# Streaming eight sampled rows behind the prompt's tokens in the channel-major projection slabs

## The chip, the core and the metric

The kernel runs on one core of one Trainium2 chip. The metric is device time in microseconds (us). The core's engines are TensorE (PE; its weight loads are shown apart as PEld), VectorE (DVE), ScalarE (ACT), GpSimd (POOL) and SyncE (SP), which only issues transfers. Matrix products read SBUF and write PSUM, which has eight banks of 512 float32 columns in each of its 128 partitions.

## The reference, cut to what matters

One layer of a hybrid decoder: normalise the input, project it with one large matrix, then dilated attention and a state-space scan, and one output projection. The change touches only the projection of 2048 prompt tokens and 8 sampled tokens (one new token of each of eight sequences):

```
h = rmsnorm(x, norm_w)                # (2048 + 8) x 1024
proj = h @ w_in                       # columns q | k | v | g | z | xbc | dt
g, xbc, dt                            # 1024, 1536 and 16 columns: used channel by channel
xc = silu(conv4(xbc) + conv_b)        # a convolution over four neighbouring tokens
```

The sampled rows of g, xbc and dt go to later stages, and so do the last three raw xbc rows of the prompt.

## The kernel before, in words

The program has four stages with a barrier between them: `project`, `attend`, `scan_a`, `finish`. All that changes lies in the second half of `project` (from line 325).

**Operands.** The normalised input lies in SBUF transposed, as `hT_hi` and `hT_lo`, each 128 x 8 x 2056: eight blocks of 128 input features by 2048 tokens, and the eight sampled rows behind them in columns 2048 to 2055. Weights come in slabs of 256 columns, split into `w_hi` and `w_lo`, two buffers deep. `product` (lines 116 to 122) makes one output tile from 24 matmuls: for each of eight feature blocks hi x hi, hi x lo, lo x hi.

**Token-major slabs** (14 of them: q, k, z and half of v; lines 493 to 508). The stationary operand is 128 tokens of `hT`, the moving one 256 weight columns. After 16 tiles, `sample_rows` (474 to 479) makes the sampled rows: the stationary operand is the eight sampled columns of `hT`, the moving one again 256 weight columns, the output 8 x 256 in `bank_s`.

**Channel-major slabs** (10 of 256 channels: four of g, six of xbc; lines 515 to 526; then a last one of 16 channels for dt, 528 to 534). A tile is 128 channels. The stationary operand is 128 weight columns, the moving one 512 tokens; four groups of 512 tokens fill the four `banks`, 24 matmuls each. After the two tiles of a slab comes `sample_rows`, as in the token-major slabs, and ACT copies the 8 x 256 result to `stage_s` (`sample_out`, 541 to 544), from which SP stores it to `proj_s` in runs of 256 neighbouring elements (`sample_store`, 743 to 746).

**Order.** Each engine runs its own list and waits on semaphores. `mm_done` counts the finished groups. `bank_free` counts the groups that ACT has taken out; it starts at 4 (`RING`, line 538), and PE waits for it ahead of each group, here of the channel-major slabs:

```
pe.wait_ge(bank_free, ALL_TOK - NORM + (2 * j + b) * CPER + m + 1)
```

At the first of these groups the count is the constant plus 4, so group i (counted from 0 over all channel-major tiles) starts once groups 0 to i - 4 have been taken out.

*The g tiles* (ACT lines 599 to 608): per tile ACT issues eight transfers that sort v (`sort_v1`), waits until the tile before has been stored from `xc` to `gT` (`xc_stored`), and then takes the groups through Silu into `xc`, whose columns are ordered by residue within each 512 tokens. SP stores `xc` to `gT` once all groups are taken (line 823). SP's first store of `gT` stands behind three stores that spread the bias table (line 741).

*The xbc tiles* (ACT 612 to 623, DVE 709 to 717, SP 825 to 833): ACT copies the groups into `xc_in`; DVE convolves all 2048 tokens in four instructions from `xc_in` into `xc` (lines 713 and 716); ACT applies Silu to `xc` (line 622); SP stores it to `xcT`. ACT copies no group of the next tile before DVE has done this tile (`conv_sum`), and in its list the Silu of this tile stands ahead of those copies.

*POOL* splits slab s + 2 into `w_hi` and `w_lo` (lines 418 and 421) and issues the load of slab s + 4 when PE has finished slab s, which it learns from the sampled rows' semaphore `s_done` (lines 455 to 470).

Of the kernel before, what the change touches and what calls it, by code (L numbers as in the profile page):

```python
# [90 lines left out]
def project(nc, io, scr):  # L91
# [9 lines left out]
    with ExitStack() as outer:  # L101
# [223 lines left out]
        with ExitStack() as ctx:  # L325
# [12 lines left out]
            sums_s, mean_s, root_s = (sb(ctx, f"{n}_s", [P, 2]) for n in ("sums", "mean", "root"))  # L338
            cached_s = sb(ctx, "cached_s", [P, len(DILATIONS), P])
            banks = [ctx.enter_context(nc.psum_tensor(f"bank{r}", [P, 512], F32)) for r in range(RING)]  # L340
            bank_s = ctx.enter_context(nc.psum_tensor("bank_s", [P, SLAB], F32))
            tables = [ctx.enter_context(nc.psum_tensor(f"tab{p}", [P, 512], F32)) for p in range(3)]
            relb = sb(ctx, "relb", [BUCKETS + 1, H])
            xc_in = sb(ctx, "xc_in", [P, TAPS - 1 + SEQ])
# [46 lines left out]
            tiles_by_residue = lambda ap: ap.rearrange("p (t i r) -> p t r i", r=16, i=8)  # L391
            residues_by_tile = lambda ap: ap.rearrange("p (t r i) -> p t r i", r=16, i=8)
            v_sorted = sem("v_sorted")
            block = ctx.enter_context(nc.Block())

            TOK_SLABS = G0 // SLAB - 2
            CH_SLABS = (DT0 - G0) // SLAB
            PER = TILES
            GROUPS = SEQ // 512
            CPER = 2 * GROUPS  # L400
            ALL_TOK = TOK_SLABS * PER
            NORM = 2 * D // SLAB * PER
# [7 lines left out]
            def _(pool):  # L410
                def load(s, b, width=SLAB):
                    load_columns(pool, s * SLAB, b, width)
# [39 lines left out]
                pool.wait_ge(qs_mean, 1)  # L452
                pool.tensor_tensor(root_s[:, :], mean_s[:, :], mhalf[:, 0:2], ALU.pow).then_inc(qs_root, 1)
                last = N_SLABS // 2 - 2
                with pool.Fori(first // 2, last) as j:
                    for b in range(2):
                        pool.wait_ge(s_done, 2 * j + b + 1)
                        pool.wait_ge(w_loaded[b], 16 * (j + 3))
                        split(2 * j + b + 2, b)
                        load(2 * j + b + 4, b)  # L460
                for b in range(2):
                    s = 2 * last + b
                    pool.wait_ge(s_done, s + 1)
                    pool.wait_ge(w_loaded[b], 16 * (last + 3))
                    split(s + 2, b)
                    if b == 0:
                        load(N_SLABS, 0, H)
                pool.wait_ge(s_done, N_SLABS - 1)
                pool.wait_ge(w_loaded[0], 16 * (N_SLABS // 2 + 2))
                split(N_SLABS, 0, H)  # L470

# [1 line left out]
            def _(pe):  # L473
# [38 lines left out]
                pe.wait_ge(qk_split, 2 * QK_GROUPS)  # L512
                for p in range(3):
                    pe.matmul(tables[p][0:H, 0:SHIFTS], relb[:, :], bucket_of[:, p, :], start=True, stop=True).then_inc(tab_made, 1)
                with pe.Fori(0, CH_SLABS // 2) as j:
                    for b in range(2):
                        s = TOK_SLABS + 2 * j + b
                        pe.wait_ge(w_split, KT * (s + 1))
                        for m in range(CPER):
                            c, g = m // GROUPS, m % GROUPS  # L520
                            pe.wait_ge(bank_free, ALL_TOK - NORM + (2 * j + b) * CPER + m + 1)
                            product(pe, banks[m % RING][:, :],
                                    lambda k: w_hi[:, b, k, c * P:(c + 1) * P], lambda k: w_lo[:, b, k, c * P:(c + 1) * P],
                                    lambda k: hT_hi[:, k, g * 512:(g + 1) * 512],
                                    lambda k: hT_lo[:, k, g * 512:(g + 1) * 512]).then_inc(mm_done, 1)
                        sample_rows(s, b).then_inc(s_done, 1)

                pe.wait_ge(w_split, KT * (N_SLABS + 1))
                for g in range(GROUPS):
                    pe.wait_ge(bank_free, ALL - NORM + g + 1)  # L530
                    product(pe, banks[g % RING][0:H, :], lambda k: w_hi[:, 0, k, 0:H], lambda k: w_lo[:, 0, k, 0:H],
                            lambda k: hT_hi[:, k, g * 512:(g + 1) * 512],
                            lambda k: hT_lo[:, k, g * 512:(g + 1) * 512]).then_inc(mm_done, 1)
                sample_rows(N_SLABS, 0, H).then_inc(s_done, 1)

            @block.scalar
            def _(act):
# [39 lines left out]
                with act.Fori(12, 14) as s:  # L577
# [5 lines left out]
                            act.copy(stage[:, r, :], banks[r][:, 0:SLAB]).then_inc(bank_free, 1)  # L583
                    sample_out(s)

                def sort_v1(g, j):

                    src = io["v_out"][bass.ds(512 * g + P * j, P), :].rearrange("(i a c) n -> c a i n", i=8, a=4)
                    for c in range(4):
                        act.dma_start(scr["v_r1"][bass.ds(512 * g + P * c + 32 * j, 32), :].rearrange("(a i) n -> a i n", a=4),  # L590
                                      src[c]).then_inc(v_sorted, 16)
# [7 lines left out]
                with act.Fori(0, D // SLAB) as s:  # L599
                    for c in range(2):  # L600
                        for j in range(2 * c, 2 * c + 2):
                            sort_v1(s, j)
                        act.wait_ge(xc_stored, 16 * (2 * s + c + 1))
                        for g in range(GROUPS):
                            n = ALL_TOK + s * CPER + c * GROUPS + g
                            act.wait_ge(mm_done, n + 1)
                            act.activation(residues(xc[:, g * 512:(g + 1) * 512]), by_residue(banks[g][:, :]), ACTF.Silu).then_inc(bank_free, 1)
                    sample_out(TOK_SLABS + s)

                for t in range(TILES):  # L610
                    sort_v0(t)
                with act.Fori(0, CONV // SLAB) as s:
                    for c in range(2):
                        m = 2 * s + c
                        act.wait_ge(raw_stored, 16 * (m + 1))
                        act.wait_ge(conv_sum, m + 1)
                        for g in range(GROUPS):
                            n = ALL_TOK + G_TILES * GROUPS + m * GROUPS + g
                            act.wait_ge(mm_done, n + 1)
                            act.copy(xc_in[:, TAPS - 1 + g * 512:TAPS - 1 + (g + 1) * 512], banks[g][:, :]).then_inc(bank_free, 1)  # L620
                        act.wait_ge(conv_sum, m + 2)
                        act.activation(xc[:, :], xc[:, :], ACTF.Silu).then_inc(conv_act, 1)
                    sample_out(TOK_SLABS + D // SLAB + s)
                act.wait_ge(xc_stored, 16 * (G_TILES + CONV // P + 1))
                for g in range(GROUPS):
                    act.wait_ge(mm_done, ALL + g + 1)
                    act.copy(xc[0:H, g * 512:(g + 1) * 512], banks[g][0:H, :]).then_inc(bank_free, 1)
                sample_out(N_SLABS, H)
                act.wait_ge(v_sorted, 16 * (4 * TILES + TILES))

            @block.vector
# [88 lines left out]
            def _(sp):  # L720
                for r in range(RING):
                    sp.sem_inc(stored[r], 16)
                sp.sem_inc(s_stored, 16)
                sp.sem_inc(xc_stored, 16)
                sp.sem_inc(raw_stored, 16)
                sp.dma_start(qkw[:, 0, :], rows_of(io["q_norm_w"], P)).then_inc(small_loaded, 16)
# [16 lines left out]
                def sample_store(s, ahead, width=SLAB):  # L743

                    sp.wait_ge(s_free, s + 2)
                    sp.dma_start(scr["proj_s"][:, bass.ds(s * SLAB + ahead, width)], stage_s[0:NB, 0:width]).then_inc(s_stored, 16)


                def store_qk(u):
                    kind, slab, quad = u // (QK_GROUPS // 2), u // 4 % 4, u % 4  # L750
# [69 lines left out]
                with sp.Fori(0, D // SLAB) as s:  # L820
                    for c in range(2):
                        sp.wait_ge(bank_free, RING + ALL_TOK - NORM + (2 * s + c + 1) * GROUPS)
                        sp.dma_start(scr["gT"][bass.ds((2 * s + c) * P, P), :], xc[:, :]).then_inc(xc_stored, 16)
                    sample_store(TOK_SLABS + s, 2 * SLAB)
                with sp.Fori(0, CONV // SLAB) as s:
                    for c in range(2):
                        m = 2 * s + c
                        sp.wait_ge(bank_free, RING + ALL_TOK - NORM + (G_TILES + m + 1) * GROUPS)
                        sp.dma_start(io["conv_p"][bass.ds(m * P, P), :], xc_in[:, SEQ:SEQ + TAPS - 1],
                                     allow_slow_non_contiguous=True).then_inc(raw_stored, 16)  # L830
                        sp.wait_ge(conv_act, m + 1)
                        sp.dma_start(scr["xcT"][bass.ds(m * P, P), :], xc[:, :]).then_inc(xc_stored, 16)
                    sample_store(TOK_SLABS + D // SLAB + s, 2 * SLAB)
                sp.wait_ge(bank_free, RING + ALL - NORM + GROUPS)
                sp.dma_start(scr["dtT"], xc[0:H, :]).then_inc(xc_stored, 16)
                sample_store(N_SLABS, 2 * SLAB, H)

                for r in range(RING):
                    sp.wait_ge(stored[r], 16 * ((TOK_SLABS - QK_SLABS) * PER // RING + 1))
                sp.wait_ge(xc_stored, 16 * (G_TILES + CONV // P + 2))  # L840
                sp.wait_ge(raw_stored, 16 * (CONV // P + 1))
                sp.wait_ge(s_stored, 16 * (N_SLABS + 2))
                sp.wait_ge(tab_spread, 48)
                sp.wait_ge(cached_stored, 16)

# [1828 lines left out]
```

## Time and profile before

| | us |
|---|---|
| median of 3 runs (2732.67, 2741.34, 2739.96) | 2739.96 |
| the profiled execution, own time | 2732.23 |
| its span from first to last instruction | 2730.6 |
| PE busy in it | 2565.3 (94%) |
| DVE busy | 1242.1 (45%) |
| ACT busy | 1001.2 (37%) |
| POOL busy | 838.6 (31%) |

The channel-major slabs lie between about 853 us and 1351 us of this span. Times in rows are in us from the span's start unless they say ns. A matmul's shown duration holds its way through the array, and matmuls overlap, so the cost of one in a stream is read from the distance between starts or between the ends of groups.

### The profile page before, as it was taken

The numbers are of one execution on the slowest core, as the hardware profiler recorded it, in microseconds if no ns is written. First come the engines' busy times: TensorE is split into PE (matmuls) and PEld (weight loads), VectorE is DVE, ScalarE is ACT, GpSimd is POOL, SyncE is SP. The second block draws the span as 40 slices with busy tenths as digits, with TensorE's granted clock in tenths as the row PEclk, the third lists the DMA queues.
The fourth block names the chain that finished last, engine by engine and source line by source line (L and its number), as shares of the span: only waits on it lengthen the run. The fifth ranks groups of instructions, "written<-read, shape, count | busy, mean of one in ns | idle before, by whom it ended". The sixth has DMA issues, their size and how long they took to land. (4 is left out here: it accounts for less than half of the span.)

```text
span 2730.6 us, 44433 instructions
## 1 busy us (share of the span) xinstructions
PE 2565.3 (94%) x16598; PEld 2252.0 (82%) x16598; DVE 1242.1 (45%) x3382; ACT 1001.2 (37%) x2053; POOL 838.6 (31%) x666
## 2 busy tenths in 40 slices
PE   7999999999999999999779999999955999978999
PEld 7999999999998888888569999999854888866675
DVE  3345545444300001544257777777625666644421
ACT  3322222222211111111148888888634554422000
POOL 1055555522121211312012433333331444433510
PEclk9999999999999999999989999999976999998999
DMA  5233444566324335211264656665436666547751
GB/s 167 89 81 93 124 120 140 147 177 207 113 74 138 123 118 183 77 47 46 82 184 136 186 161 184 181 181 167 107 82 210 206 189 209 187 145 255 288 184 56
DMA packets 203328, 399.09 MB, mean 146 GB/s; under 512 B 60963, under 2 KB 120531, under 8 KB 189268
## 3 DMA queue, kind: packets, MB, share of 16 engines
q1 hardware_dynamic: 159220, 229.77, 28.0%
q0 software_dynamic: 38160, 145.83, 16.3%
q10 hardware_dynamic: 5760, 20.97, 2.2%
q8 instruction: 120, 1.97, 0.3%
q14 instruction: 68, 0.56, 0.1%
HBM read 276.72 MB, written 141.93 MB: 153 GB/s over the span
## 5 line engine op out<-in xcount | busy, mean ns | idle before, releaser
L119 PE MATMUL bank<-w_hi,hT_hi 128*128 128x256 f32 x1792 | 507.0, 283 | 5.5 <-POOLq L430 2.8
L121 PE MATMUL bank<-w_hi,hT_lo 128*128 128x256 f32 x1792 | 503.8, 281 | 0.0
L120 PE MATMUL bank<-w_lo,hT_hi 128*128 128x256 f32 x1792 | 502.3, 280 | 0.0
L119 PEld LDWEIGHTS bank<-w_hi,hT_hi 128*128 128x128 f32 x1792 | 337.7, 188 | 6.3 <-POOLq L430 3.1
L121 PEld LDWEIGHTS bank<-w_hi,hT_lo 128*128 128x128 f32 x1792 | 338.1, 189 | 0.0
L120 PEld LDWEIGHTS bank<-w_lo,hT_hi 128*128 128x128 f32 x1792 | 337.6, 188 | 0.0
L1279 PE MATMUL obank<-turned_p,v_in 128*128 128x128 f32 (+1 forms) x1632 | 316.4, 327 | 15.4 <-ACT turned_p L1446 14.4
L1408 ACT ACTIVATE score<-score,ntop_sb 128x256 f32<-128x256 f32 (+1 forms) x768 | 290.3, 457 | 32.3 <-DMA ntop_t<-ntop 32.3
L1279 PEld LDWEIGHTS obank<-turned_p,v_in 128*128 128x128 f32 x1632 | 253.8, 193 | 31.9 <-ACT turned_p L1446 15.6
L418 POOL TENSOR_TENSOR w_hi<-w_raw,zero 128x256 fp32r<-128x256 f32 (+1 forms) x80 | 101.1, 1264 | 544.9 <-PE bank_s L121 288.8
L119 PE MATMUL bank<-hT_hi,w_hi 128*128 128x512 f32 (+1 forms) x672 | 265.9, 396 | 0.0
L121 PE MATMUL bank<-hT_hi,w_lo 128*128 128x512 f32 (+1 forms) x672 | 265.7, 395 | 0.0
L120 PE MATMUL bank<-hT_lo,w_hi 128*128 128x512 f32 (+1 forms) x672 | 264.1, 393 | 0.0
L1327 DVE CUSTOM_DVE_ANT_0 score<-front,bias_sb 128x256 f32<-128x256 f32 (+1 forms) x768 | 247.0, 363 | 10.9 <-issue 9.7
L435 POOL TENSOR_TENSOR rsq<-msq,mhalf 128x4 f32<-128x4 f32 x128 | 129.8, 1014 | 184.4 <-DVE msq L649 184.1
L1263 PE MATMUL back<-ident_a,score 128*128 128x128 f32 x1200 | 184.7, 274 | 0.2 <-ACT score L1408 0.2
L713 DVE TENSOR_SCALAR xc<-xc_in,cw,cb 128x2048 f32<-128x2048 f32 x12 | 16.2, 1346 | 345.8 <-ACT xc_in L620 345.8
L1236 PE MATMUL front<-k_hi,q_r 128*128 128x256 f32 x480 | 148.5, 330 | 9.5 <-DVE top L1327 7.7
L1263 PEld LDWEIGHTS back<-ident_a,score 128*128 128x128 f32 x1200 | 147.0, 143 | 11.7 <-ACT score L1408 0.3
L121 PEld LDWEIGHTS bank<-hT_hi,w_lo 128*128 128x128 f32 (+1 forms) x672 | 123.3, 183 | 33.4
L120 PEld LDWEIGHTS bank<-hT_lo,w_hi 128*128 128x128 f32 (+1 forms) x672 | 123.2, 183 | 32.9
L119 PEld LDWEIGHTS bank<-hT_hi,w_hi 128*128 128x128 f32 (+1 forms) x672 | 123.1, 183 | 32.5 <-issue 0.6
(337 smaller groups left out, 5245.0 us busy)
## 6 DMA issues: line engine op xcount, KB each, us to landing
qk<-xc_in SPq DMA_DIRECT2D x64, 512.0 KB, 5.0
w_raw<-w_in POOLq DMA_DIRECT2D x26, 1024.0 KB, 7.7
q_st<-qk POOLq DMA_DIRECT2D x16, 1024.0 KB, 5.3
k_hi<-qk POOLq DMA_DIRECT2D x16, 1024.0 KB, 7.0
k_lo<-qk POOLq DMA_DIRECT2D x16, 1024.0 KB, 9.5
v_in<-v_r POOLq DMA_DIRECT2D x16, 1024.0 KB, 7.9
cum_all<-cum SPq DMA_DIRECT2D x16, 1024.0 KB, 9.5
xcT<-xc SPq DMA_DIRECT2D x12, 1024.0 KB, 3.9
```

The costliest lines, as they stand in the source:

```text
L119: pe.matmul(out, lhs_hi(k), rhs_hi(k), start=k == 0, stop=False)
L120: pe.matmul(out, lhs_hi(k), rhs_lo(k), start=False, stop=False)
L121: last = pe.matmul(out, lhs_lo(k), rhs_hi(k), start=False, stop=k == KT - 1)
L418: pool.tensor_tensor(w_hi[:, b, ks, 0:width], w_raw[:, b, ks, 0:width], with_axes(zero[:, :], [[0, n], [0, width]]), ALU.add).then_inc(w_h ...
L435: pool.tensor_tensor(rsq[:, n % 2, :], msq[:, n % 2, :], mhalf[:, :], ALU.pow).then_inc(q_root, 1)
L713: dve.tensor_scalar(xc[:, :], xc_in[:, 0:SEQ], w[:, 0:1], cb[:, bass.ds(m, 1)], ALU.mult, ALU.add).then_inc(conv_step, 1)
L1236: pe.matmul(out, lhs, with_axes(k_hi[:, b, 0:1], axes, first), start=True, stop=False)
L1263: last = pe.transpose(back[g % 2][:, n * P:(n + 1) * P], score[:, b, at:at + P], ident[:, :])
L1279: last = pe.matmul(obank[m["bank"]][:, m["col"]:m["col"] + m["n"]], v_in[:, p, (P + 1) * m["v"][1] + P * b:(P + 1) * m["v"][1] + P * b + P ...
L1327: last = dve.tensor_tensor_reduce(out=score[:, b, at:at + w], in0=front[place_at % 2][:, 2 * P * s + skip:2 * P * s + skip + w], in1=bias[ ...
L1408: act.activation(score[:, b, at:at + w], score[:, b, at:at + w], ACTF.Exp, bias=ntop[:, b, n:n + 1]).then_inc(exp_done, 1)
```

## The change

In the channel-major slabs and in the dt slab, `sample_rows` is gone. The 2056 columns of `hT` are cut into five groups in place of four: four of 416 columns and one of 392, whose last eight are the sampled rows. `bank_s` grows to a whole bank of PSUM and is the fifth bank. ACT takes five groups per tile (in the g tiles eight pieces, since `xc` is ordered within blocks of 512 tokens), and ahead of the fifth it copies the eight sampled columns, 128 channels x 8, to a new tile `stage_t`, for which it waits until the store before has landed (`t_stored`). SP stores `stage_t` transposed, 1024 elements one by one, 20 times, and 16 x 8 at the end. POOL waits for `mm_done` in place of `s_done`. `RING`, and with it the starting count of `bank_free`, stays 4; `GROUPS` becomes 5. Before the first channel-major group PE waits once until the last token-major rows in `bank_s` have been taken.

```
-            bank_s = ctx.enter_context(nc.psum_tensor("bank_s", [P, SLAB], F32))
+            bank_s = ctx.enter_context(nc.psum_tensor("bank_s", [P, 512], F32))
+            five = banks + [bank_s]
+            stage_t = sb(ctx, "stage_t", [P, NB])
...
-            GROUPS = SEQ // 512
+            SPANS = [(416 * g, 416) for g in range(4)] + [(1664, SEQ - 1664 + NB)]
+            GROUPS = len(SPANS)
...
+                with pool.Fori(TOK_SLABS // 2, last) as j:
+                    for b in range(2):
+                        pool.wait_ge(mm_done, ALL_TOK + (2 * j + b + 1 - TOK_SLABS) * CPER)
...
+                pe.wait_ge(s_free, TOK_SLABS + 1)
                 with pe.Fori(0, CH_SLABS // 2) as j:
...
                             pe.wait_ge(bank_free, ALL_TOK - NORM + (2 * j + b) * CPER + m + 1)
-                            product(pe, banks[m % RING][:, :],
+                            at, n = SPANS[g]
+                            product(pe, five[g][:, 0:n],
...
-                                    lambda k: hT_hi[:, k, g * 512:(g + 1) * 512],
-                                    lambda k: hT_lo[:, k, g * 512:(g + 1) * 512]).then_inc(mm_done, 1)
-                        sample_rows(s, b).then_inc(s_done, 1)
+                                    lambda k: hT_hi[:, k, at:at + n], lambda k: hT_lo[:, k, at:at + n]).then_inc(mm_done, 1)
...
+                def samples_out(u, rows=P):
+
+                    act.wait_ge(t_stored, 16 * (u + 1))
+                    act.copy(stage_t[0:rows, :], bank_s[0:rows, SPANS[-1][1] - NB:SPANS[-1][1]]).then_inc(t_ready, 1)
...
+                            if g == GROUPS - 1:
+                                samples_out(2 * s + c)
+                            for quad, a, b, at in pieces(g):
+                                last = act.activation(residues(xc[:, quad * 512:(quad + 1) * 512])[:, :, a // 16:b // 16],
+                                                      by_residue(five[g][:, at:at + b - a]), ACTF.Silu)
+                            last.then_inc(bank_free, 1)
...
+                            if g == GROUPS - 1:
+                                samples_out(G_TILES + m)
+                            at, n = SPANS[g][0], min(SPANS[g][1], SEQ - SPANS[g][0])
+                            act.copy(xc_in[:, TAPS - 1 + at:TAPS - 1 + at + n], five[g][:, 0:n]).then_inc(bank_free, 1)
...
+                def store_samples(u, rows=P):
+
+                    sp.wait_ge(t_ready, u + 1)
+                    sp.dma_start(scr["proj_s"][:, bass.ds(G0 + u * P, rows)].rearrange("n p -> p n"), stage_t[0:rows, :],
+                                 allow_slow_non_contiguous=True).then_inc(t_stored, 16)
```

SP issues `store_samples` right after the `gT` store of a g tile, and in an xbc tile between the small `conv_p` store and the wait for the tile's Silu.

## Rows read from the trace of the kernel before

**Rows 1.** Engine totals of the page: busy us, share, instructions.
```profile
PE 2565.3 (94%) x16598; PEld 2252.0 (82%) x16598; DVE 1242.1 (45%) x3382; ACT 1001.2 (37%) x2053; POOL 838.6 (31%) x666
```

**Rows 2.** Stretches: us, busy per engine (instructions), PE clock, DMA share, GB/s.
```profile
650.00:750.00 100.00, 100.00 (x848) 98.60 (x847) 38.31 (x24) 23.80 (x44) 19.84 (x6) 1.00 0.48 142
905.00:945.00 40.00, 40.00 (x174) 32.31 (x173) 0.00 (x0) 4.19 (x7) 5.38 (x2) 1.00 0.27 102
```

**Rows 3.** Timeline of ACT in the g tiles: start, us, instruction, [idle before].
```profile
870.19 0.60 ACT L607 ACTIVATE xc<-bank 128x512 f32<-128x512 f32 x1 [4.98 <-PE bank L121]
875.77 0.60 ACT L607 ACTIVATE xc<-bank 128x512 f32<-128x512 f32 x1 [4.98 <-PE bank L121]
897.48 2.07 ACT L607 ACTIVATE xc<-bank 128x512 f32<-128x512 f32 x4 [21.11 <-DMA gT<-xc]
...
923.21 0.60 ACT L607 ACTIVATE xc<-bank 128x512 f32<-128x512 f32 x1 [4.98 <-PE bank L121]
...
970.65 0.60 ACT L607 ACTIVATE xc<-bank 128x512 f32<-128x512 f32 x1 [4.98 <-PE bank L121]
```

**Rows 4.** Weight loads of the token-major tiles, by line and form: busy us, mean ns.
```profile
L121 PEld LDWEIGHTS bank<-w_hi,hT_lo 128*128 128x128 f32 x1792 | 338.1, 189 | 0.0
```

**Rows 5.** The stores of gT: issue on SP (ns min/median/max), landing us min/median/max.
```profile
L823 SPq DMA_DIRECT2D gT<-xc x8: 332/340/10795, 876.6 to 1041.2; - x8
...
DMA to landing us min/median/max: 3.8/5.2/20.8
```

**Rows 6.** PE's waits in the two halves of project: us, times, longest; clock.
```profile
PE bank L119 <- POOLq L430: 2.8, 1, 2.8
PE bank L119 <- ACT stage L574: 2.6, 1, 2.6
...
136.00:146.00 10.00, 7.18 (x62) 6.02 (x60) 2.42 (x3) 2.54 (x3) 1.06 (x3) 1.00 0.16 43
571.30:574.60 3.30, 3.30 (x15) 3.30 (x16) 0.00 (x0) 0.73 (x3) 0.00 (x0) 0.50 1.04 351
```

**Rows 7.** Timeline of ACT around the end of an xbc slab.
```profile
1087.86 0.59 ACT L620 COPY xc_in<-bank 128x512 f32<-128x512 f32 x1 [5.00 <-PE bank L121]
1104.74 1.92 ACT L622 ACTIVATE xc<-xc 128x2048 f32<-128x2048 f32 x1 [16.29 <-DVE xc L716]
1106.56 0.34 ACT L544 COPY stage_s<-bank_s 8x256 f32<-8x256 f32 x1
1106.81 1.53 ACT L620 COPY xc_in<-bank 128x512 f32<-128x512 f32 x3
```

**Rows 8.** Timeline of DVE and POOL there, and of each by itself.
```profile
1088.62 1.35 DVE L713 TENSOR_SCALAR xc<-xc_in,cw,cb 128x2048 f32<-128x2048 f32 x1 [13.47 <-ACT xc_in L620]
1090.12 14.59 DVE L716 SCALAR_TENSOR_TENSOR xc<-xc_in,cw,xc 128x2048 f32<-128x2048 f32 x3
1115.22 7.35 DVE L716 SCALAR_TENSOR_TENSOR xc<-xc_in,cw,xc 128x2048 f32<-128x2048 f32 x3
...
1043.33 3.59 POOL L418 TENSOR_TENSOR w_hi<-w_raw,zero 128x2048 fp32r<-128x2048 f32 x1 [37.42 <-issue]
1047.07 4.61 POOL L421 TENSOR_TENSOR w_lo<-w_raw,w_hi 128x2048 fp32r<-128x2048 f32 x1
1090.88 5.05 POOL L418 TENSOR_TENSOR w_hi<-w_raw,zero 128x2048 fp32r<-128x2048 f32 x1 [37.64 <-PE bank_s L121]
1096.07 6.49 POOL L421 TENSOR_TENSOR w_lo<-w_raw,w_hi 128x2048 fp32r<-128x2048 f32 x1
```

**Rows 9.** Transfers of small runs: conv_b (1536 single elements), conv_p (128 runs of three).
```profile
L731 SPq DMA_DIRECT2D cb<-conv_b x1: 1906/1906/1906, 146.5 to 146.5; - x1
DMA to landing us min/median/max: 5.6/5.6/5.6
...
DMA to landing us min/median/max: 1.9/2.2/9.2
```

**Rows 10.** SP at the end of project.
```profile
1350.71 0.33 SPq L835 DMA_DIRECT2D dtT<-xc  x1
1351.10 0.31 SPq L746 DMA_DIRECT2D proj_s<-stage_s  x1
```

More of the change, by code:

```diff
@@ L393, in project @@
             v_sorted = sem("v_sorted")
+            t_ready, t_stored = sem("t_ready"), sem("t_stored")
             block = ctx.enter_context(nc.Block())
@@ L454, in _ @@
                 last = N_SLABS // 2 - 2
-                with pool.Fori(first // 2, last) as j:
+                with pool.Fori(first // 2, TOK_SLABS // 2) as j:
                     for b in range(2):
@@ L460, in _ @@
                         load(2 * j + b + 4, b)
+                with pool.Fori(TOK_SLABS // 2, last) as j:
+                    for b in range(2):
+                        pool.wait_ge(mm_done, ALL_TOK + (2 * j + b + 1 - TOK_SLABS) * CPER)
+                        pool.wait_ge(w_loaded[b], 16 * (j + 3))
+                        split(2 * j + b + 2, b)
+                        load(2 * j + b + 4, b)
                 for b in range(2):
                     s = 2 * last + b
-                    pool.wait_ge(s_done, s + 1)
+                    pool.wait_ge(mm_done, ALL_TOK + (s + 1 - TOK_SLABS) * CPER)
                     pool.wait_ge(w_loaded[b], 16 * (last + 3))
@@ L467, in _ @@
                         load(N_SLABS, 0, H)
-                pool.wait_ge(s_done, N_SLABS - 1)
+                pool.wait_ge(mm_done, ALL_TOK + (N_SLABS - 1 - TOK_SLABS) * CPER)
                 pool.wait_ge(w_loaded[0], 16 * (N_SLABS // 2 + 2))
@@ L530, in _ @@
                     pe.wait_ge(bank_free, ALL - NORM + g + 1)
[L531 to L534, printed above, removed]
+                    at, n = SPANS[g]
+                    product(pe, five[g][0:H, 0:n], lambda k: w_hi[:, 0, k, 0:H], lambda k: w_lo[:, 0, k, 0:H],
+                            lambda k: hT_hi[:, k, at:at + n], lambda k: hT_lo[:, k, at:at + n]).then_inc(mm_done, 1)
             @block.scalar
@@ L584, in _, with pieces @@
                     sample_out(s)
+                def samples_out(u, rows=P):
+                    act.wait_ge(t_stored, 16 * (u + 1))
+                    act.copy(stage_t[0:rows, :], bank_s[0:rows, SPANS[-1][1] - NB:SPANS[-1][1]]).then_inc(t_ready, 1)
+                def pieces(g):
+                    at, n = SPANS[g][0], min(SPANS[g][1], SEQ - SPANS[g][0])
+                    out, t = [], at
+                    while t < at + n:
+                        end = min(at + n, (t // 512 + 1) * 512)
+                        out.append((t // 512, t % 512, end - t // 512 * 512, t - at))
+                        t = end
+                    return out
                 def sort_v1(g, j):
@@ L606, in _ @@
                             act.wait_ge(mm_done, n + 1)
-                            act.activation(residues(xc[:, g * 512:(g + 1) * 512]), by_residue(banks[g][:, :]), ACTF.Silu).then_inc(bank_free, 1)
-                    sample_out(TOK_SLABS + s)
+                            if g == GROUPS - 1:
[4 more added lines that the diff above has]
+                            last.then_inc(bank_free, 1)
                 for t in range(TILES):
@@ L619, in _ @@
                             act.wait_ge(mm_done, n + 1)
-                            act.copy(xc_in[:, TAPS - 1 + g * 512:TAPS - 1 + (g + 1) * 512], banks[g][:, :]).then_inc(bank_free, 1)
+                            if g == GROUPS - 1:
+                                samples_out(G_TILES + m)
+                            at, n = SPANS[g][0], min(SPANS[g][1], SEQ - SPANS[g][0])
+                            act.copy(xc_in[:, TAPS - 1 + at:TAPS - 1 + at + n], five[g][:, 0:n]).then_inc(bank_free, 1)
                         act.wait_ge(conv_sum, m + 2)
                         act.activation(xc[:, :], xc[:, :], ACTF.Silu).then_inc(conv_act, 1)
-                    sample_out(TOK_SLABS + D // SLAB + s)
                 act.wait_ge(xc_stored, 16 * (G_TILES + CONV // P + 1))
@@ L626, in _ @@
                     act.wait_ge(mm_done, ALL + g + 1)
-                    act.copy(xc[0:H, g * 512:(g + 1) * 512], banks[g][0:H, :]).then_inc(bank_free, 1)
-                sample_out(N_SLABS, H)
+                    if g == GROUPS - 1:
+                        samples_out(G_TILES + CONV // P, H)
+                    at, n = SPANS[g][0], min(SPANS[g][1], SEQ - SPANS[g][0])
+                    act.copy(xc[0:H, at:at + n], five[g][0:H, 0:n]).then_inc(bank_free, 1)
                 act.wait_ge(v_sorted, 16 * (4 * TILES + TILES))
@@ L723, in _ @@
                 sp.sem_inc(s_stored, 16)
+                sp.sem_inc(t_stored, 16)
                 sp.sem_inc(xc_stored, 16)
@@ L823, in _ @@
                         sp.dma_start(scr["gT"][bass.ds((2 * s + c) * P, P), :], xc[:, :]).then_inc(xc_stored, 16)
-                    sample_store(TOK_SLABS + s, 2 * SLAB)
+                        store_samples(2 * s + c)
                 with sp.Fori(0, CONV // SLAB) as s:
@@ L830, in _ @@
                                      allow_slow_non_contiguous=True).then_inc(raw_stored, 16)
+                        store_samples(G_TILES + m)
                         sp.wait_ge(conv_act, m + 1)
                         sp.dma_start(scr["xcT"][bass.ds(m * P, P), :], xc[:, :]).then_inc(xc_stored, 16)
-                    sample_store(TOK_SLABS + D // SLAB + s, 2 * SLAB)
                 sp.wait_ge(bank_free, RING + ALL - NORM + GROUPS)
                 sp.dma_start(scr["dtT"], xc[0:H, :]).then_inc(xc_stored, 16)
-                sample_store(N_SLABS, 2 * SLAB, H)
+                store_samples(G_TILES + CONV // P, H)
                 for r in range(RING):
@@ L841, in _ @@
                 sp.wait_ge(raw_stored, 16 * (CONV // P + 1))
-                sp.wait_ge(s_stored, 16 * (N_SLABS + 2))
+                sp.wait_ge(s_stored, 16 * (TOK_SLABS + 1))
+                sp.wait_ge(t_stored, 16 * (G_TILES + CONV // P + 2))
                 sp.wait_ge(tab_spread, 48)
```

## The prediction

> **What bounds the kernel now.** I read the engine totals first: PE is busy 94% of the span [rows 1]. In the part that changes, the stretches show it without a gap: 40.00 of 40.00 us busy at a granted clock of 1.00, full speed, 2.4 GHz [rows 2]. The list of PE's waits names two in this line's stages, 2.8 and 2.6 us, both long before the channel-major slabs [rows 6]; between 853 and 1351 us it has none. So the length of this stage is the sum of PE's matmuls, and ACT, DVE, POOL and the queues count only where the change makes PE wait for them.
>
> **The price of a matmul.** ACT takes each group as PE finishes it, so two takings give a group's time: 875.77 - 870.19 = 5.58 us for 24 matmuls of 512 columns, 232.5 ns each [rows 3]. The same moment of two neighbouring slabs is 970.65 - 923.21 = 47.44 us apart [rows 3]; less eight groups (44.64) this leaves 2.80 us for `sample_rows`, 116.7 ns for each of its 24 matmuls of 256 columns. In the token-major stage 848 matmuls of 256 columns with 128-column weights fill 100 us: 117.9 ns [rows 2]. So the eight sampled rows cost as much as 128 would. A weight load there lasts 189 ns, longer than that distance, and holds nobody up [rows 4]; so the loads do not bound 416 columns either.
>
> No row has 416 or 392 columns. The straight line through 117.9 ns at 256 and 232.5 at 512 gives 0.448 ns per column and 3.3 ns besides: 189.5 and 178.8 ns. I take it, as both ends carry 128-column weights. Bounds: in proportion to columns (454 ps each) 188.9 and 178.0; or, if all that 512 columns cost above 512 cycles at 2.4 GHz (213.3 ns) were a fixed 19.2 ns, 192.5 and 182.5.
>
> **PE's sum.** After: a tile is 4 x 24 x 189.5 + 24 x 178.8 ns = 22.48 us, a slab 44.97. Before: 47.44. Ten slabs save 10 x 2.47 = **24.7 us** (bounds 17.1 and 26.2). The dt slab's groups grow from 4 x 5.58 = 22.32 to 22.48 us, while its small sampled rows ran beside ACT's last copy: **+0.2 us**.
>
> **Five banks, but a count of four.** The starting count of `bank_free` stays 4, so a group still starts only when the group four ahead of it has been taken out. Before, group i reused the bank of i - 4, which was one tile back. Now the fifth group of a tile waits until the *first group of the same tile* has been taken: PE wants that 4 x 4.55 = 18.19 us after the tile's start. Before, the same taking was needed only at the next tile's start, 22.32 us on, and after a slab 2.8 us later still. So whatever delays ACT's first taking by more than 18.2 us now stops PE. Two rows come so late.
>
> *The first g tiles.* ACT's first taking of the second tile stands at 897.48, held by the landing of `gT`'s first store, which took 20.8 us where the median is 5.2 [rows 3, 5]. That store stands behind the bias spreading, which does not change. PE's first tile begins at 875.77 - 22.32 - 0.2 (ACT starts about 0.2 behind PE) = 853.25; the fifth group of the second tile is due at 853.25 + 22.48 + 18.19 = 893.9, and its permission comes at 897.48 + 0.5 (Silu of 416 columns, scaled from 0.60) + 0.1 = 898.1: **+4.1 us**, once. After 2.6 us of idle PE got half the clock for 3.3 us [rows 6]; after 2.8 us near 140 it did not. I add **+1.7 us** (3.3 at half speed), bounds 0 and 3.4.
>
> *The xbc tiles during a split.* When a slab ends, POOL's split runs beside the convolution of its second tile, and DVE's three steps take 14.59 us where they take 7.35 alone; POOL's two take 5.05 and 6.49 where they take 3.59 and 4.61 alone [rows 8]. The last group of that tile is taken at E = 1087.86, the Silu starts at E + 16.88 (four such rows, the last at 1247.05), and ACT is free for the next tile's first group at 1106.56 = E + 18.70 (the sampled copy there is gone) [rows 7]. That copy takes 0.5: permission at E + 19.3. PE started the next tile at E - 0.2 and wants it at E + 18.0. I take **1.3 us** for each of the four full-sized splits beside an xbc tile: **+5.2 us**. Below: if the shared work ends earlier, 0. Above: POOL now starts 2.8 us earlier, ahead of DVE's first step; if that step waits too, 2 each. These are short stalls, below both gaps of [rows 6], so I add no clock. In the other xbc tiles the chain is 7.24 us shorter and ends well before 18 us.
>
> The Trainium skill has a rule for this pair (SBUF — State Buffer, Who interferes with whom): VectorE and GpSimd share a port pair, and whichever issues first holds it for its whole instruction. The rows agree: POOL's 5.05 is its free 3.5 behind the rest of DVE's running step. By that rule, with POOL first, the convolution would end about 0.2 us later than before, 1.5 us of stall per split and 0.8 us more in all.
>
> **What is hidden.** ACT has four more Silu pieces per g tile and a sampled copy; a g tile needs under 5 us of ACT in 22. POOL's new wait lets its split start earlier, 45 us before it is needed. PE's one wait for `bank_s` is covered by the bias-table products. SP issues 21 transfers of single elements in place of 11 of long runs. The nearest row is `conv_b`: 1536 single elements, 1.9 us on SP, 5.6 us to land; three-element runs land in 2.2 [rows 9]. So 1024 land in some 4 to 6 us. Behind the store on SP stand only a wait that ends some 10 us later and the next tile's store; behind ACT's new wait for `t_stored` stands the fifth taking, a whole tile (22 us) after the store was issued. Cost 0; were the cover gone, see the slow rival. At the end the sampled store still stands right behind `dtT` [rows 10]; a few tenths either way.
>
> **Sum.** -24.7 + 0.2 + 4.1 + 1.7 + 5.2 = -13.5 us. The profiled execution took 2732.23 us (span 2730.6), 0.28% under the median 2739.96; so 2718.7 for it, and by the same ratio **2726 us** against the median. A measurement of this kernel can tell about 0.3%, 8 us, from no change.
>
> **The rivals.**
> *No stall (17%).* The landing of `gT` comes earlier or the shared work of POOL and DVE ends by E + 15.5 (if only DVE's steps with two inputs meet POOL). Then only the matmuls speak: -24.5, 2715. For it: ACT's slack is missed by just 1.3 us. Against it: the four waits of 16.3 us are alike, and the 20.8 us landing has a cause that stays.
> *A cost per matmul (20%).* A group of 416 costs nearer the fixed-cost bound, or the half clock follows several stalls. Gain 17.1, less 11 to 17: between -6 and 0, 2734 to 2740. Against it: 256 columns cost just over half of 512.
> *Slower: the single-element store (8%).* Each `stage_t` must land before the next tile's samples are copied. If a landing takes L, tiles cannot follow faster than about L + 0.5; this decides once L passes 23 us, and at L = 25 the 20 tiles cost 20 x (25.5 - 23.72) = +36 us, 2776. For it: `gT` landed after 20.8 us once. Against it: 5.6 us for 1536 elements [rows 9]. The Trainium skill (DMA: Bandwidth & Descriptors, Rules for kernel authors) says a non-contiguous last dimension lowers to one descriptor per element and should be rearranged; no row here shows such a store to HBM.
>
> **How the numbers follow.** My forecast, -13.5, between -8 and -19, gets 55%. With no stall it makes 72% for faster; the second rival is the 20% for within 0.3%; the third is the 8% for slower. The range reaches from the no-stall case at the proportional bound (2714) to the end of the second rival (2740).
>
> **What would show it.** Right: groups of 4.55 and 4.29 us; a PE wait of about 4 us near 894 us on ACT's Silu and four of 1 to 2 us on ACT's copies, all at fifth groups; `project` ending 13 us earlier; later stages as before. Wrong: no such waits; groups above 4.6 us; ACT waiting for `stage_t`'s store in every tile; or PE at half clock in this stage for more than 4 us.

## The result, and the profile after

The changed kernel takes 2767.86 us (median of four runs, 2760.36 to 2777.48); the kernel before took 2739.8 beside it. The ratio is 1.0108, 95% interval [1.0081, 1.0134]: **slower by 28 us**, where 13.5 us less was forecast. The profiled execution took 2765.66 us, its span is 2763.6, 33.0 more than before.

Engine totals of the page, as in [rows 1]:

```profile
PE 2548.3 (92%) x16838; PEld 2323.1 (84%) x16838; DVE 1234.7 (45%) x3382; ACT 1000.8 (36%) x2108; POOL 826.1 (30%) x666
```

PE is busy 17.0 us *less* than before, with 240 matmuls more; the time went into gaps. The list of waits of all engines between 845 and 1420 us (us in total, times, longest):

```profile
ACT xc L634 <- DMA gT<-xc: 133.8, 7, 32.3
ACT stage_t L598 <- DMA proj_s<-stage_t: 38.2, 5, 10.2
...
PE bank_s L119 <- ACT xc L634: 26.5, 6, 15.3
...
ACT xc_in L651 <- issue: 21.5, 1, 21.5
...
PE bank_s L119 <- ACT xc_in L651: 11.9, 5, 9.0
```

PE stands for 26.5 + 11.9 = 38.4 us, always at `bank_s`, the fifth group. Behind 26.5 of them stands ACT's Silu of the g tiles (L634), which itself waits for the landing of `gT`. Next the two kinds of store by their lines, `gT` (L862, answering [rows 5]) and the single elements (L785, which [rows 9] were to bound): issue on SP in ns, then issue to landing in us.

```profile
L862 SPq DMA_DIRECT2D gT<-xc x8: 332/332/11057, 881.1 to 1075.3; - x8
...
DMA to landing us min/median/max: 7.7/16.7/32.0
...
L785 SPq DMA_DIRECT2D proj_s<-stage_t x21: 382/383/3372, 892.3 to 1377.7; - x21
...
DMA to landing us min/median/max: 4.4/13.9/32.7
```

`gT` lands after 16.7 us where it took 5.2. The new store, 4 KB, lands after 13.9 us where I had estimated 4 to 6. How this reaches PE is in ACT's timeline of the g tiles and the first xbc tile, answering [rows 3]:

```profile
880.39 0.50 ACT L634 ACTIVATE xc<-bank_s 128x384 f32<-128x384 f32 x1
...
913.15 1.94 ACT L634 ACTIVATE xc<-bank 128x416 f32<-128x416 f32 x7 [32.26 <-DMA gT<-xc]
...
972.11 0.17 ACT L598 COPY stage_t<-bank_s 128x8 f32<-128x8 f32 x1 [7.63 <-DMA proj_s<-stage_t]
...
987.57 1.93 ACT L634 ACTIVATE xc<-bank 128x416 f32<-128x416 f32 x7 [14.90 <-DMA gT<-xc]
...
1074.60 0.17 ACT L598 COPY stage_t<-bank_s 128x8 f32<-128x8 f32 x1 [7.69 <-DMA proj_s<-stage_t]
...
1074.78 21.59 ACTq L618 DMA_DIRECT2D v_r<-v_out  x16
1096.71 1.73 ACT L651 COPY xc_in<-bank 128x416 f32<-128x416 f32 x4 [21.55 <-issue]
1108.62 0.17 ACT L598 COPY stage_t<-bank_s 128x8 f32<-128x8 f32 x1 [10.17 <-DMA proj_s<-stage_t]
```

ACT is done with the first g tile at 880.9 and can touch `xc` again only at 913.15; PE had stopped at 898.4, in front of the second tile's fifth group. Later the 16 sorts of v take ACT 21.59 us to issue, and PE stops again. Before, they took 11.69:

```profile
1043.45 11.69 ACTq L594 DMA_DIRECT2D v_r<-v_out  x16
```

A second path runs through the wait for the store itself. In the fourth, sixth and eighth g tile (972.11, 1023.71 and 1074.60) ACT stands 7.6 to 7.7 us in front of `stage_t` until the store before has landed (28.4, 28.1 and 27.9 us after its issue). By PE's timeline the fifth group had been finished 4.5 us earlier each time. The `gT` store or the sorts of v behind it start that much later, and PE's next stops are 2.3, 1.9 and 9.0 us long. The clock follows the gaps, as the stretches show (busy per engine, then the granted PE clock, DMA share, GB/s), answering [rows 2, 6]:

```profile
898.40:903.70 5.30, 0.04 (x1) 0.00 (x0) 0.00 (x0) 0.00 (x0) 0.00 (x0) 1.00 0.37 11
903.70:917.30 13.60, 3.57 (x11) 3.58 (x12) 0.00 (x0) 1.94 (x7) 0.00 (x0) 0.50 0.11 20
1088.20:1091.40 3.20, 0.04 (x1) 0.00 (x0) 0.00 (x0) 0.00 (x0) 0.00 (x0) 1.00 1.00 164
1091.40:1101.60 10.20, 4.33 (x13) 4.33 (x14) 0.00 (x0) 1.73 (x4) 0.00 (x0) 0.50 1.02 234
```

A granted clock of 0.50 is the 1.2 GHz level. What PE lost by it is half of what it was busy at it: 3.57 and 4.33 here, 3.40 at 989 and 3.40 at 1040, together 14.7 us, so 7.4 us.

**The balance of the stage.** From the first channel-major matmul to the end of the last one:

| profiled kernel | stage | PE idle (gaps over 0.4) | busy at half clock | stage less idle less half of that |
|---|---|---|---|---|
| before | 496.9 | 0 | 0 | 496.9 |
| after | 519.2 | 38.4 | 14.8 | 473.4 |
| e1: samples in runs | 484.4 | 9.2 | 6.0 | 472.2 |
| e2: five ahead | 501.3 | 22.0 | 15.2 | 471.7 |
| e3: both | 473.8 | 2.4 | 0 | 471.4 |
| e4: before, with the stores | 512.9 | 10.4 | 11.0 | 497.0 |
| e5: each element 512 bytes apart | 482.1 | 7.6 | 4.4 | 472.3 |
| e6: runs in the g tiles only | 483.0 | 8.6 | 4.1 | 472.3 |
| e7: turned on TensorE | 474.0 | 0 | 0 | 474.0 |
| e8: 64 bytes apart | 483.6 | 9.0 | 3.8 | 472.7 |
| e9: 8 bytes apart | 492.6 | 16.2 | 8.1 | 472.5 |

The last column holds only matmuls: 497 with the old columns, 471 to 474 with the new ones. So the stage went 496.9 - 23.5 + 38.4 + 7.4 = 519.2. The other 10.8 of the span's 33.0 us lie outside: the stage starts 4.5 us later, `attend` 2.4 later still, and the rest is 3.9 longer. They are not explained: the start lies between 856.0 and 857.9 in every later profile, e4's with the old slabs among them, and what follows `attend`'s start varies from 1356.9 to 1370.3 us over these eleven profiles without an order in it.

### The profile page after: what moved, and what is told of

Its sections match the earlier page's. It is cut to its first block and busy times, and to the rows that moved or that the text cites. A ratio compares the mean times of both kernels' runs of the same rounds, so it can differ in the third digit from the quotient of the medians.

```text
span 2763.6 us, 45034 instructions
## 1 busy us (share of the span) xinstructions
PE 2548.3 (92%) x16838; PEld 2323.1 (84%) x16838; DVE 1234.7 (45%) x3382; ACT 1000.8 (36%) x2108; POOL 826.1 (30%) x666
## 5 line engine op out<-in xcount | busy, mean ns | idle before, releaser
L1319 PEld LDWEIGHTS obank<-turned_p,v_in 128*128 128x128 f32 x1632 | 253.3, 192 | 33.5 <-ACT turned_p L1486 16.7
L422 POOL TENSOR_TENSOR w_hi<-w_raw,zero 128x256 fp32r<-128x256 f32 (+1 forms) x80 | 94.2, 1177 | 579.5 <-PE bank_s L121 431.9
L1367 DVE CUSTOM_DVE_ANT_0 score<-front,bias_sb 128x256 f32<-128x256 f32 (+1 forms) x768 | 247.0, 363 | 10.6 <-issue 9.5
L120 PE MATMUL bank<-hT_lo,w_hi 128*128 128x416 f32 (+1 forms) x672 | 236.4, 352 | 0.0
L119 PE MATMUL bank<-hT_hi,w_hi 128*128 128x416 f32 (+1 forms) x672 | 235.6, 351 | 0.0
L121 PE MATMUL bank<-hT_hi,w_lo 128*128 128x416 f32 (+1 forms) x672 | 235.4, 350 | 0.0
L745 DVE TENSOR_SCALAR xc<-xc_in,cw,cb 128x2048 f32<-128x2048 f32 x12 | 24.7, 2060 | 374.7 <-ACT xc_in L651 363.6
L570 ACT ACTIVATE squares<-bank 128x256 f32<-128x256 f32 x128 | 49.4, 386 | 267.4 <-PE bank L121 256.4
L679 DVE TENSOR_REDUCE ssq<-squares 128x4 f32<-128x256 f32 x128 | 53.7, 420 | 196.1 <-ACT squares L570 196.0
L1406 DVE COPY turned_p<-back 128x512 f32<-128x512 f32 (+1 forms) x160 | 106.1, 663 | 66.9 <-PE back L1303 66.0
```

The costliest lines, as they stand in the source:

```text
L119: pe.matmul(out, lhs_hi(k), rhs_hi(k), start=k == 0, stop=False)
L120: pe.matmul(out, lhs_hi(k), rhs_lo(k), start=False, stop=False)
L121: last = pe.matmul(out, lhs_lo(k), rhs_hi(k), start=False, stop=k == KT - 1)
L422: pool.tensor_tensor(w_hi[:, b, ks, 0:width], w_raw[:, b, ks, 0:width], with_axes(zero[:, :], [[0, n], [0, width]]), ALU.add).then_inc(w_h ...
L1319: last = pe.matmul(obank[m["bank"]][:, m["col"]:m["col"] + m["n"]], v_in[:, p, (P + 1) * m["v"][1] + P * b:(P + 1) * m["v"][1] + P * b + P ...
L1367: last = dve.tensor_tensor_reduce(out=score[:, b, at:at + w], in0=front[place_at % 2][:, 2 * P * s + skip:2 * P * s + skip + w], in1=bias[ ...
```

## The experiments

Theory A: the columns of the slabs got cheaper as forecast; the single-element store holds up the other queues, and with PE only four groups ahead this becomes a stall. Rivals: the groups themselves cost more; or the count of four would stall PE without the store. All runs are compared with the kernel before on the same chip (medians 2733 to 2735 there). In e1, e3, e5, e6, e8 and e9 the samples go to a scratch tensor, and the later stages read a filler in their place, copied once from the weights early in `project`; e6 does so for g and dt, and stores xbc as the changed kernel does.

**e1: the samples stored in runs.**

```
-  sp.dma_start(scr["proj_s"][:, bass.ds(G0 + u * P, rows)].rearrange("n p -> p n"), stage_t[0:rows, :], ...)
+  sp.dma_start(scr["proj_t"][bass.ds(u * P, rows), :], stage_t[0:rows, :])
```

> The sampled columns go to a scratch array of their own as 128 runs of 32 bytes in place of 1024 single elements; the sampled parts of g, xbc and dt that later stages read are a filler. Theory A (the single-element stores hold up all other transfers, so that the stores of gT land late and ACT's first taking of each g tile with them): gT lands in 4 to 6 us again but for the first, PE's waits in the g tiles shrink from 35 us to about 4, and the time is 2715 to 2727 us (25.8 us of matmuls saved, less some 4 + 2 + 3 of stalls). Theory B (the count of four in front of five narrower groups is enough by itself, whatever the store): the waits stay, about 2765.

2720.37 us, ratio 0.9949 [0.9932, 0.9966]. `gT`'s store, the new store, and PE's waits in the stage:

```profile
L862 SPq DMA_DIRECT2D gT<-xc x8: 332/332/12703, 885.5 to 1046.9; - x8
...
DMA to landing us min/median/max: 5.0/7.1/18.2
...
DMA to landing us min/median/max: 1.8/2.9/10.5
...
PE bank_s L119 <- ACT xc L634: 6.3, 1, 6.3
PE bank_s L119 <- ACT xc_in L651: 2.9, 4, 0.8
```

The same bytes from the same tile land in 2.9 us, `gT` in 7.1, and PE has the five waits that I had forecast, and no other. By the two ratios 1.59%, some 44 us, lie between this kernel and the changed one, which differ in this store and in the filler: the result is theory A's.

**e2: PE five groups ahead**, the store as in the changed kernel.

```
-  pe.wait_ge(bank_free, ALL_TOK - NORM + (2 * j + b) * CPER + m + 1)
+  pe.wait_ge(bank_free, ALL_TOK - NORM + (2 * j + b) * CPER + m)
...
-  pe.wait_ge(bank_free, ALL - NORM + g + 1)
+  pe.wait_ge(bank_free, ALL - NORM + g)
```

> PE waits for the group five ahead in place of four; the single-element stores stay. Theory B: the waits at fifth groups go, 2715 to 2725. Theory A: the deeper ring gives PE 4.3 us more per tile, but in the g tiles each tile still waits for the landing of the store before (18 to 28 us), so two tiles still take some 49 us or more in place of 45; the first wait shrinks from 15 to 11 us; 2745 to 2760.

2747.43 us, 1.0047 [1.0033, 1.0061]. PE's waits in the stage, and the landing of `gT`:

```profile
PE bank L119 <- ACT xc L634: 18.2, 3, 9.4
PE bank L119 <- ACT xc_in L651: 3.8, 2, 3.2
...
DMA to landing us min/median/max: 7.6/16.1/30.3
```

The landings stay as they were, and one more group of cover (4.5 us) takes 16 of the 38 us of stalls away, as theory A had it. The store is the cause, the count sets how much of it PE feels.

**e3: e1 and e2 together.**

> Both edits, runs of 32 bytes and five ahead (again with a filler for the sampled parts). Under both theories no wait of PE over 1 us is left in the stage and what the matmuls save is seen whole: 2740 - 25.5 = 2714, between 2709 and 2720. If it is not under e1 by 4 us or more, the short stalls priced ahead of the result did not exist.

2709.28 us, 0.9909 [0.9884, 0.9935]. PE's one wait in the stage, and `gT`:

```profile
PE bank L119 <- ACT xc L634: 2.4, 1, 2.4
...
DMA to landing us min/median/max: 5.2/7.0/16.8
```

Inside the range, at its lower edge. The four short stalls at the splits are gone and the first is down from 6.3 to 2.4. So the stalls from the count of four were real: 11 us between e1 and e3 (10.6 in the stage).

**e4: the kernel before, with the stores alone.** At the same 20 places SP stores a 128 x 8 constant as single elements to a scratch tensor:

```
+  sp.dma_start(scr["proj_x"][:, bass.ds(G0 + u * P, P)].rearrange("n p -> p n"), stage_x[:, :], ...)
```

> The kernel before, with the 20 single-element stores added at the places where the change has them (of a constant, to a scratch array); nobody waits for them but the end of the stage. Theory A: gT lands after 14 to 30 us here too; the four groups of 512 leave PE 22.3 us and after a slab 25, so only the first g tile and the first xbc tile stop it, by some 5 to 12 us each and some half clock: 2745 to 2765. Theory B: no change, 2738 to 2743.

2756.42 us, 1.0076 [1.0049, 1.0103]. PE's waits in the stage (it had none), and the landing of `gT` and of the stores:

```profile
PE bank L119 <- ACT xc L609: 6.5, 1, 6.5
PE bank L119 <- ACT xc_in L622: 3.9, 1, 3.9
...
DMA to landing us min/median/max: 8.9/15.4/24.7
...
DMA to landing us min/median/max: 8.3/13.5/34.7
```

Nobody waits for these stores before the stage ends, and still the old slabs stall: 10.4 us, and 5.5 more at half clock. So what the store does to other transfers is enough to stop PE, without any wait for `t_stored`. No run takes out that wait alone; its part of the changed kernel's stalls is read from the timeline only. The sorts of v in e4:

```profile
1056.47 25.00 ACTq L596 DMA_DIRECT2D v_r<-v_out  x16
```

**e5: every element apart.** Is it the number of elements, or that they lie close? In the changed kernel the 128 elements of a sampled row fill 512 neighbouring bytes. Here each gets 512 bytes of its own.

```
+  sp.dma_start(scr["proj_w"][bass.ds(u * P, rows), :].rearrange("p (n f) -> p n f", n=NB)[:, :, 0], stage_t[0:rows, :], ...)
```

> The changed kernel, with every sampled element still stored as one element, in the same number of stores and at the same places in SyncE's stream, but each to a stretch of 512 bytes of its own in a scratch tensor (no two elements share one); the sampled g, xbc and dt columns in proj_s are a filler copied from w_in. Theory A1 (the elements of a store lie 4 bytes apart in the same 512-byte lines, and several queues rewrite the same line): the stores land in 4 to 6 us in quiet tiles, gT's stores in 5 to 7 us, and the time is that of the version with 32-byte runs, 2720 to 2728 us. Theory A2 (it is the number of single elements that costs): the stores land in 10 to 14 us in quiet tiles as before, the gT stores in 12 to 18, and the time is 2755 us or more.

2722.32 us, 0.9962 [0.9948, 0.9976]. `gT`, then the single elements:

```profile
DMA to landing us min/median/max: 5.6/7.1/21.4
...
DMA to landing us min/median/max: 2.4/4.7/23.3
```

As many single elements as before, and the time is that of e1, although the first nine stores, beside the g tiles' traffic, still take 7.0 to 23.3 us. **It is closeness, not number.**

**e8 and e9: how close.** As e5 with stretches of 64 and of 8 bytes (`"proj_w": (21 * P, NB * 16)` and `NB * 2` in place of `NB * P`).

> As the version in which every sampled element goes to a stretch of its own, with stretches of 64 bytes in place of 512: the eight samples of one channel lie 64 bytes apart in one line of 512 bytes, and that line belongs to this channel alone. The sampled g, xbc and dt columns in proj_s are a filler. Theory A1a (a line of 512 bytes can be written by one element at a time, whoever writes it): stores land in 8 to 14 us in quiet tiles, 2740 us or more. Theory A1b (only elements in the same 64 bytes, or from several queues in the same line, wait for each other): stores land in 4 to 6 us, 2718 to 2728 us.

> The same with stretches of 8 bytes: the eight samples of one channel lie in 64 bytes, those of eight neighbouring channels in one line of 512 bytes, so a line takes 64 single elements, half as many as in the changed kernel (128 to a line), but of neighbouring channels instead of all 128. The sampled columns in proj_s are a filler. If many elements in one line are enough to make them wait: stores land in 8 to 14 us in quiet tiles and the time is 2740 us or more. If it takes elements that come from several queues at once (the changed kernel's lines are filled by all 128 channels): stores land in 4 to 6 us, 2718 to 2728 us.

e8: 2722.48 us, 0.9954 [0.9937, 0.9971]; e9: 2735.41 us, 1.0006 [0.9993, 1.002]. The single elements of e8, then of e9:

```profile
DMA to landing us min/median/max: 2.4/4.9/23.1
```

```profile
DMA to landing us min/median/max: 3.6/7.3/27.8
```

Eight elements to 512 bytes cost almost nothing (4.9 us against 4.7); 64 take 7.3; the changed kernel's 128 take 13.9. e9 came out between its two expectations, so no sharp border was found. From e8 to e9 only the distance changes. From e9 to the changed kernel the layout changes too: there the eight samples of a channel lie in eight rows, 26,688 bytes apart, and no run spreads the elements within those rows. Whether elements in the same 64 bytes (1, 8 and 16 in these three) or in the same 512 (8, 64, 128) hold each other up, and whether it matters that several queues write there, is open.

**e6: runs in the g tiles only.**

```
   store_samples(2 * s + c)          # g tiles: as in e1
...
-  store_samples(G_TILES + m)        # xbc tiles: as in the changed kernel
+  sp.wait_ge(t_ready, G_TILES + m + 1)
+  sp.dma_start(scr["proj_s"][:, bass.ds(G0 + (G_TILES + m) * P, P)].rearrange("n p -> p n"), stage_t[:, :], ...)
```

> The changed kernel with the sampled columns of the eight g tiles stored as 128 runs of 32 bytes to a scratch tensor, those of the xbc tiles and of dt still as single elements; the sampled g columns in proj_s are a filler. Theory A (the single-element store holds the other queues' packets, and the time is lost where gT's store, the sorts of v and the weights share the queues, which is the g tiles and what follows them): most of the loss goes, 2720 to 2734 us, gT landing 5 to 7 us, and no stall of 5 us or more behind the g tiles. Theory B (every single-element store costs alike, by the number of them): 13 of 21 stores are left, so some 60 per cent of the 47 us between the changed kernel and the one with runs stays: 2745 to 2755 us.

The dt samples went in runs too, so twelve single-element stores were left and not thirteen. 2725.93 us, 0.9973 [0.9962, 0.9984]. The twelve single-element stores of the xbc tiles:

```profile
L871 SPq DMA_DIRECT2D proj_s<-stage_t x12: 382/383/383, 1067.6 to 1318.2; - x12
...
DMA to landing us min/median/max: 9.6/12.1/20.3
```

They are as slow as ever, and the stage takes no longer than with e1 (483.0 against 484.4; over the whole kernel the ratio is 0.0024 higher, with intervals that overlap). **The damage to the stage is done by eight stores**, those of the g tiles, where ACT waits for `gT` and issues the sorts of v.

**e7: samples kept in SBUF and turned on TensorE.** `stage_t` holds all 21 tiles; eight transposes ahead of the xbc tiles and twelve ahead of dt, DVE copies them out, SP stores long rows; PE five groups ahead; only dt's 128 elements are stored singly.

```
+  last = pe.transpose(tables[at // 4][0:NB, at % 4 * P:(at % 4 + 1) * P], stage_t[:, u, :], ident4[:, :])
...
+  dve.tensor_copy(to, tables[at][0:NB, :]).then_inc(t_copied, 1)
...
+  sp.dma_start(scr["proj_s"][:, G0:C0], rows_t[:, :])
```

> The changed kernel with TensorE's waits five groups ahead, and with the samples kept in SBUF by tile (stage_t of 21 x 8 columns), turned by 8 small TensorE transposes ahead of the xbc tiles and by 12 ahead of dt, copied by VectorE and stored as long rows; single elements remain for dt's 16 heads alone. Everything is computed and stored. Theory A (the columns of the slabs are cheaper by 25 us, and the single-element stores and the count of four took that back): 2709 to 2722 us, 2 to 8 us over the version with runs and five ahead because of the transposes and the waits at them. Rival (the turning waits for ACT's last tile and stops TensorE long enough that its clock falls twice): 2722 to 2735 us.

2719.25 us, 0.9952 [0.9936, 0.9968]. This computes and stores all that the kernel before does, and is the fastest such kernel here: 0.5% under before and, by the two ratios, 1.56% or some 43 us under the changed one. The first eight transposes in PE's timeline, PE's one wait in the stage, and the whole stage as one stretch:

```profile
1037.57 1.04 PE L534 MATMUL tab<-ident,stage_t 128*8 128x128 f32 x8
...
PE bank L119 <- ACT xc L653: 0.4, 1, 0.4
...
853.00:1331.00 478.00, 477.63 (x2567) 460.18 (x2565) 132.75 (x56) 74.68 (x162) 85.08 (x28) 1.00 0.30 106
```

The transposes take 1.04 us for eight, no gap follows, and the clock is 1.00 throughout. Its stage is as long as e3's; the 10 us between their medians lie outside the stage, in the part that varies from profile to profile, and are not explained.

## Why the prediction was wrong

**The step that failed** is "Cost 0" for the 21 transfers of single elements, under *What is hidden*. I priced their landing at 4 to 6 us from `conv_b` [rows 9], which is a load: it reads single elements, where this store writes them. The store took 13.9 us, and 21.4 in the middle of the nine that left before 1110 us. So the cover that I gave ACT's wait for `t_stored`, a whole tile of 22 us, did not hold in the g tiles: four of their eight stores took 27.9 to 32.7 us. ACT waited for this store five times, 38.2 us in all, and by the timeline the first three waits lead to stops of PE. My estimate from the 4.5 us of delay in each: without them some 9 of the 38.4 us and the two stretches of half clock at 989 and 1040 would go. The greater part comes from what I left out altogether, who shares the queues *with* the store: `gT` (5.2 to 16.7 us), the sorts of v (11.69 to 21.59 us of issue), and e4 shows both without the rest of the change (15.4 us, and 25.00 us of issue). For the g tiles I even had the chain in hand, from `gT`'s landing through ACT's first taking to PE's fifth group, and used it for one late landing; with the new store in the queues PE stood there six times.

**Slower rival.** It named the right operation and nearly the right time (2776), with a chance of 8%, but the nearness of the time is luck: its path needed landings above 23 us in every tile. Four of the 21 were that long, the median was 13.9, and e4 loses time though no tile waits for the store. Its counter-evidence was the same load. The Trainium skill's rule on non-contiguous last dimensions, cited there (DMA: Bandwidth & Descriptors, Rules for kernel authors), should have weighed more: e1, the same elements in contiguous runs of eight, is some 44 us faster. The same page (Specifications) says that transfers below 512 bytes are done by read-modify-write. That alone does not tell the runs apart: the pieces of e1, e5 and e8 are below 512 bytes too, and they land in 2.9, 4.7 and 4.9 us against the changed kernel's 13.9. No run here shows the mechanism itself.

**What held.** *PE's sum*: two quiet tiles of the changed kernel end at these takings, by ACT's timeline:

```profile
1309.74 0.49 ACT L651 COPY xc_in<-bank_s 128x384 f32<-128x384 f32 x1
...
1332.17 0.49 ACT L651 COPY xc_in<-bank_s 128x384 f32<-128x384 f32 x1
```

22.43 us for a tile, 22.48 forecast; ten slabs save 10 x (47.44 - 44.86) = 25.8 us, 24.7 forecast, and the balance gives 23.5 to 25.5. *The first g tile*: 4.1 us forecast, 6.3 in e1, and 3.0 instead of 1.7 for the clock; PE reached that wait 40.8 us after the stage's start, 40.65 by my sum. *The splits*: four stalls as forecast, but 0.7 to 0.8 us instead of 1.3, since the Silu starts 16.30 us after the last group's copy instead of 16.88, as two rows of that slab's end show, answering [rows 7]:

```profile
1172.30 0.49 ACT L651 COPY xc_in<-bank_s 128x384 f32<-128x384 f32 x1
1188.60 1.91 ACT L653 ACTIVATE xc<-xc 128x2048 f32<-128x2048 f32 x1 [15.81 <-DVE xc L748]
```

POOL now starts first and runs its free 3.59 us, and DVE's first step takes 4.00 us instead of 1.35, ending 1.09 us after POOL's step:

```profile
1172.95 4.00 DVE L745 TENSOR_SCALAR xc<-xc_in,cw,cb 128x2048 f32<-128x2048 f32 x1 [13.58 <-ACT xc_in L651]
...
1172.27 3.59 POOL L422 TENSOR_TENSOR w_hi<-w_raw,zero 128x2048 fp32r<-128x2048 f32 x1 [35.11 <-PE bank_s L121]
```

The Trainium skill's rule that I set beside this term (SBUF — State Buffer, Who interferes with whom) is borne out by that order. What came out otherwise is my sum from it, an end 0.2 us later. The convolution ended 0.6 us earlier, since each step that was held up ended 0.15 to 0.26 us sooner behind the other engine's than its free time (1.09 for 1.35, then POOL's 4.46 for 4.61, then DVE's 7.15 for 7.35). The condition of the first rival, that only DVE's steps with two inputs meet POOL, did not hold. *The end*: the sampled store still follows `dtT` by 0.4 us (1377.35 and 1377.73), as in [rows 10]. Without the store's harm the stage of e1 is 12.6 us shorter than before; my sum was 13.5. That is close in part by luck: the first tile cost 2.2 us more and its clock 1.3 more than I had put, the splits 2.3 less.

## What to carry to other kernels

Price a new transfer twice: by who waits for it, and by who shares the queues with it; a store off every path can still delay the transfers that are on one. A transposing store that drops single 4-byte elements side by side into memory is the case to look for: keep the samples in SBUF, turn them on an engine and store rows, which cost 1 us for eight tiles here. And count how many groups ahead the producer may run: here one more bank gave PE no more lead while its semaphore still counted four, and that cost 11 us between e1 and e3.

## What the runs showed of the hardware

Where little else moves, the single elements leave quickly and land late. The store issued at 1173.48 lands after 9.5 us. The transfers from 1173 to 1184 us, 40 slices, first the share of the queues in tenths, then GB/s; its elements and the small `conv_p` store are all there is until the next load of weights:

```profile
DMA  0002067300000000000000000000000000000049
GB/s 0 0 2 4 0 6 7 3 0 0 0 0 0 0 0 0 0 0 0 0 0 0 0 0 0 0 0 0 0 0 0 0 0 0 0 0 0 0 15 134
```

They have left by about 1175.2, and nothing moves until the store lands at 1183.0. In the g tiles `gT` shows a like delay beside them. Its second store, issued at 920.7, has 128 rows of 8 KB; from 920.7 to 925.1 us, when it is the only transfer issued with pieces of that size, the queues took:

```profile
DMA packets 921, 1.06 MB, mean 240 GB/s; under 512 B 792, under 2 KB 792, under 8 KB 793
```

So all 128 rows had left by 925.1, and the store landed at 934.8. The fourth store shows the same; in the third a part left late. Next the transfers between 900 and 912 us, in the same form:

```profile
DMA  0109300058000000004004013050221132110111
GB/s 0 9 0 72 7 0 0 0 17 10 0 0 0 0 0 0 0 15 15 0 0 58 20 7 27 15 60 10 17 70 36 51 77 74 28 55 27 55 55 55
```

The mean over this stretch is 24 GB/s, with slices of nothing, although `gT`'s megabyte, issued at 881, has still to land and ACT waits for it. Whoever looks for busy queues finds them nearly idle. The same 1024 elements spread 64 bytes apart land in 4.9 us, and `gT` in 7.1 (medians of e8). Against that, a matmul's price was almost exactly in proportion to its columns (22.43 us a tile, 22.41 by proportion), so the eight rows cost what eight columns should.
